# Hybrid attention and expert-retrieval block: where chunk 0's pair searches of heads 2 to 7 stand in the order of work

## The chip, the core and the metric

The kernel runs on one core of a Trainium2 chip. The metric is the device time of one execution in microseconds. The core's engines run side by side, each through its own list of instructions in strict order, and wait for one another by semaphores: TensorE (PE in the profile; its weight loads are PEld) multiplies, VectorE (DVE) and ScalarE (ACT) work on elements, GpSimd (POOL) issues the gathers, SyncE (SP) issues the plain loads and stores.

## What is computed

1024 tokens of 1024 features pass through one block: an RMS norm, a combined projection, stick-breaking attention beside a short gated convolution, an output projection with residual, and then, on another RMS norm, PEER: retrieval of single-neuron experts by product keys. The PEER part, of which the change moves a piece:

```python
q = (xc @ wq).reshape(PEER_CHUNK, PEER_HEADS, PEER_DK)        # 128 tokens, 8 heads
s1 = einsum('thd,hnd->thn', q[..., :D_HALF], keys[0])         # 128 scores a half
s2 = einsum('thd,hnd->thn', q[..., D_HALF:], keys[1])
v1, i1 = top_k(s1, 16)
v2, i2 = top_k(s2, 16)
cand = v1[..., :, None] + v2[..., None, :]                    # 256 pairs a head
best, pos = top_k(cand, 16)
idx = take(i1 * 128 + i2, pos)
g = softmax(best)
act = gelu(einsum('td,thkd->thk', xc, u_tab[idx]))            # 128 experts a token
out = einsum('thk,thkd->td', g * act, v_tab[idx])
```

A last residual and a final RMS norm follow.

## The kernel before

**Chunks and batches.** The tokens are eight chunks of 128, in BATCHES [[0], [1, 2], [3, 4, 5], [6, 7]] (line 34). What comes ahead of the experts of a batch, its *front*, is done for all its chunks at once: norm_x, turn_h and store_h bring the normed x into hT; 24 projection tiles (proj) are read out by store_proj, gate_h, conv_tap2 and conv_taps; then attention blocks, output projection, second norm; then 16 query tiles (query, store_query, key_scores, top_keys), one for each half of a head; and the pair searches. The experts of a chunk, its *groups*, gather 128 slots (8 heads by 16) of 128 rows of 8 KB each, from a table with u and v side by side, into a ring of eight slots. Chunk 0 has 32 groups of four slots.

**A group** has three parts. Part 0 lets POOL copy the group's indices (L728) and issue its gathers (L737), each once VectorE and TensorE are done with the slot's last content, and lets VectorE take the dots of its first two slots (L1134); part 1 the dots of the other two, and gelu on ScalarE (L776); part 2 the weights (L1143), the diagonal matrices of them on ScalarE (L780), the matmuls of diagonal by gathered row on TensorE (L959, for the first 512 columns), and the sums of the other columns on VectorE (L1154). In a *narrow* group TensorE takes two slots of four and VectorE sums the other two over all 1024 columns. In a *wide* group TensorE takes all columns (L963 as well) and VectorE sums nothing. narrow_groups() makes those groups narrow that stand between the projections and the output projection of a larger batch, wide_groups() makes those wide that follow the first pair search of the next batch.

**A pair search** (search(), line 87) of batch 0 takes two heads: pair_sums and top_pairs on VectorE, gate_start two steps later with gate_exp and two spreads on ScalarE, look_up, and experts, after which POOL may use the indices (s_exp, asked by found(c, h)). Its candidates lie in xn[:, 1] (big(0)), its spread values in acc[:, 1], and the candidates left after the first eight in left_pairs, a view of lb. lb is also the tile of attention blocks, and its first half, hcs, that of the projection tile hc. The key lists that it reads (tk(), line 449) lie in ocT, into which conv_taps of the next batch writes.

**The order** is one list, made by timeline() (line 194), that every engine follows for its part. For batch 0 it places front steps one after another, and from the step after the first experts on one part of a group of chunk 0 behind each step. From the last step of batch 0 on it places parts of chunk 0 one by one, and behind each as many steps of batch 1's front as the share of parts done asks for by the weights in COST; at the end of the chunk both are used up. The same is done for batch 2 beside chunks 1 and 2, and for batch 3 beside chunks 3 to 5. In the order before, part 1 of group 3 is the last that stands in batch 0's front; norm_x 1 stands behind (3, 2), norm_x 2 behind (4, 0), proj 0 of batch 1 behind (5, 0), the first attention block behind (10, 1), the first query behind (18, 0). Narrow groups are 6 to 16, wide ones 25 to 31. ScalarE changes its set of tables (L755) between steps in EXP_STEPS and gelu.

**Waits around the change.** load_x of batch 1 waits for the last key scores (TensorE then no longer reads hT) and for the norm of the chunk ahead, since both use xb[:, 0]. store_h of batch 1, which writes hT, waits on s_exp for the last search of chunk 0:

```python
elif name == "store_h":
    c, = args
    if c > 0:
        act.wait_ge(s_exp, found(BATCHES[batch_of(c)][0] - 1, PH - 1))
```

TensorE takes banks of PSUM in turn, six in all, and waits until the last holder's reader is done. SP loads weight tiles into eight slots, one as each is used up, and x and the spilled rows between them.

Of the kernel before, what the change touches and what calls it, by code (L numbers as in the profile page):

```python
# [24 lines left out]
P = 128  # L25
# [15 lines left out]
LISTS = 2 * PH  # L41
SLOTS = PH * TOPK
EARLY_PARTS = 1
PARTS = 3
BODIES = SLOTS // 8
RING = 8
# [54 lines left out]
def front_steps(bi):  # L101
# [64 lines left out]
    for t in range(LISTS):  # L166
        at(k, "pe", "query", bi, t)
        at(k + 2, "act", "store_query", bi, t)
        at(k + 3, "pe", "key_scores", bi, t)
        at(k + 4, "dve", "top_keys", bi, t)  # L170
        k += 1
        if bi == 0 and (t + 1) % (2 * hs) == 0:

            search(at, k + 4, chunks[0], t // 2 + 1 - hs)
    if bi > 0:
        k += 4
        for c in chunks:
# [2 lines left out]
                k += 4  # L180
    return [steps[i] for i in sorted(steps)]

COST = {"gate_h": 0.9, "conv_taps": 1.6, "att_soft": 0.8, "att_carry": 0.6, "gain_mix": 1.2, "add_mix": 1.3,
# [8 lines left out]
def timeline():  # L194
# [18 lines left out]
    for step in front_steps(0):  # L213
        out += phases(step)
        if known:
            for _ in range(EARLY_PARTS):
                if chunk0[early][0] < known:
                    out.append(("group", 0, *chunk0[early]))
                    early += 1
        for eng, name, *args in step:  # L220
            if name == "experts":
                if not known:
                    out.append(("front", "sp", "load_chunk", 0))
                known = (args[1] + heads_per_search(0)) * TOPK // group_of(0)
    steps = {bi: front_steps(bi) for bi in range(1, len(BATCHES))}
    total = {bi: sum(weight(bi, s) for s in st) for bi, st in steps.items()}

# [3 lines left out]
    for c in range(CHUNKS):  # L231
        busy = next((bi for bi, (a, b) in span.items() if a <= c < b), None)
        if busy is None:
            out.append(("body", c, 0, 1))
            if c > 0:
                out += [("front", "act", "final_root", c - 1),
                        ("front", "dve", "final_scale", c - 1), ("front", "sp", "store_y", c - 1)]
            if c + 1 < CHUNKS:
                out.append(("front", "sp", "load_chunk", c + 1))
            out.append(("body", c, 1, BODIES - 2))  # L240
            out.append(("body", c, BODIES - 1, 1))
        else:
            a, b = span[busy]
            ahead = early * group_of(0) if a == 0 else 0
            for g in range(groups_of(c)):
                for part in range(PARTS):
                    done = (c - a) * SLOTS * PARTS + (g * PARTS + part + 1) * group_of(c) - ahead
                    if done <= 0:
                        continue
                    out.append(("group", c, g, part))  # L250
                    goal = total[busy] * (done + 0.01) / ((b - a) * SLOTS * PARTS - ahead)
                    while nxt[busy] < len(steps[busy]) and spent[busy] < goal:
                        if part == 1 and dve_time(steps[busy][nxt[busy]]) > LONG_STEP:
                            break
                        spent[busy] += weight(busy, steps[busy][nxt[busy]])
                        out += phases(steps[busy][nxt[busy]])
                        nxt[busy] += 1
                if g == (groups_of(c) // 4 if c + 1 < b else groups_of(c) * 7 // 8):
                    out.append(("front", "sp", "load_chunk", c + 1))
                if g == 0 and c > 0:  # L260
                    out += [("front", "act", "final_root", c - 1)]
                if g == groups_of(c) // 32 and c > 0:
                    out += [("front", "dve", "final_scale", c - 1), ("front", "sp", "store_y", c - 1)]
            if c + 1 == b:
                while nxt[busy] < len(steps[busy]):
                    out += phases(steps[busy][nxt[busy]])
                    nxt[busy] += 1
# [77 lines left out]
def build(nc, x, w_in, w_out, wq, keys, uv, cols_in, g_ffn, g_fin, out):  # L345
# [43 lines left out]
    with ExitStack() as ctx:  # L389
# [19 lines left out]
        rs = sb("rs", [P, 512])  # L409
        ab = sb("ab", [P, 2, 512])  # L410
        srch = sb("srch", [P, 10 * 4 * TOPK])
        idx = sb("idx", [P, KEEP, SLOTS], U32)
        gate = sb("gate", [P, KEEP, SLOTS])
        cur_idx = sb("cur_idx", [P, RING], U32)
# [33 lines left out]

        def tk(c, half, what, h=None):
            lc = BATCHES[batch_of(c)].index(c)  # L450
            o = lc * 4 * SLOTS + (2 * half + what) * SLOTS
            v = oflat[:, o:o + SLOTS]
            if h is not None:
                v = v[:, h * TOPK:(h + 1) * TOPK]
            return v
# [1 line left out]

        NPAIR = FULL_ROWS * TOPK + TOPK - FULL_ROWS
        REGION = 4 * TOPK * TOPK
        left_pairs = lb[:, :, :].rearrange("p a t -> p (a t)")  # L460
        n4 = 4 * TOPK
        best, pos = srch[:, 0:n4], srch[:, n4:2 * n4].bitcast(U32)
        pos_ab = srch[:, 2 * n4:4 * n4].bitcast(U32)
# [285 lines left out]
        def _(act):  # L749
# [33 lines left out]
            def front(name, args):  # L783
# [14 lines left out]
                    nc.scalar.activation(xb[:, 1, :], xb[:, 0, :], ACT.Copy, scale=st[:, 2:3]).then_inc(s_hn, 1)  # L798
                elif name == "store_h":
                    c, = args  # L800
                    if c > 0:
                        act.wait_ge(s_exp, found(BATCHES[batch_of(c)][0] - 1, PH - 1))
                    for k in range(KD):
                        u = ("turn_h", c, k // 4)
                        if k % 4 == 0:
# [296 lines left out]
        def _(dve):  # L1102
# [55 lines left out]
            def front(name, args):  # L1158
# [142 lines left out]
                elif name == "top_pairs":  # L1301
                    c, h0, first = args
                    heads = []
                    for i in (first, first + 1):
                        o = i * TOPK
                        heads.append((big(c)[0][:, i * NPAIR:(i + 1) * NPAIR],
                                      left_pairs[:, i * NPAIR:(i + 1) * NPAIR], best[:, o:o + TOPK],
                                      pos[:, o:o + TOPK]))
                    for cv, left, v, ix in heads:
                        ins = nc.vector.max(out=v[:, 0:8], in_=cv)  # L1310
# [131 lines left out]
```

## Time and profile before

| | us |
|---|---|
| median of 3 runs | 3209.47 |
| lowest, highest | 3203.84, 3215.98 |
| profiled execution, device time | 3206.89 |
| its span in the profile | 3204.9 |
| PE busy (7374 matmuls) | 2382.0, 74% |
| DVE busy | 2484.7, 78% |
| ACT busy | 998.2, 31% |
| POOL busy | 1522.2, 47% |
| moved by DMA | 1209.13 MB, 377 GB/s over the span |

Busy time is what instructions took by the profile; idle time of an engine matters only where it sets the end. The granted clock of TensorE was 0.869 of full speed as a mean. The chunks end at line 1394, whose eight instances lie between 644.6 and 3198.1 us. Times in the timelines are microseconds from the start of the span.

### The profile page before, as it was taken

The numbers are of one execution on the slowest core, as the hardware profiler recorded it, in microseconds if no ns is written. First come the engines' busy times: TensorE is split into PE (matmuls) and PEld (weight loads), VectorE is DVE, ScalarE is ACT, GpSimd is POOL, SyncE is SP. The second block draws the span as 40 slices with busy tenths as digits, with TensorE's granted clock in tenths as the row PEclk, the third lists the DMA queues.
The fourth block names the chain that finished last, engine by engine and source line by source line (L and its number), as shares of the span: only waits on it lengthen the run. The fifth ranks groups of instructions, "written<-read, shape, count | busy, mean of one in ns | idle before, by whom it ended". The sixth has DMA issues, their size and how long they took to land.

```text
span 3204.9 us, 28933 instructions
## 1 busy us (share of the span) xinstructions
PE 2382.0 (74%) x7374; PEld 1260.0 (39%) x7374; DVE 2484.7 (78%) x5530; ACT 998.2 (31%) x2280; POOL 1522.2 (47%) x1488
## 2 busy tenths in 40 slices
PE   8659887679889887776877877777687755555655
PEld 7538454246545444222654433334333311111111
DVE  1566769966898879888677888869977688878887
ACT  2131521331465411234115756412122221112112
POOL 0132332433443433555545545544455567776775
PEclk9879988889898998898988999979888987777777
DMA  6879699899987999999999999999999999999998
GB/s 243 306 303 364 237 368 371 335 358 406 359 340 304 403 382 356 349 387 378 419 419 401 381 368 407 401 420 415 379 394 417 417 422 422 422 421 422 422 422 353
DMA packets 184027, 1209.13 MB, mean 377 GB/s; under 512 B 20560, under 2 KB 20560, under 8 KB 52432
## 3 DMA queue, kind: packets, MB, share of 16 engines
q0 software_dynamic: 147456, 1073.81, 82.9%
q1 hardware_dynamic: 36432, 133.73, 10.9%
q8 instruction: 56, 0.92, 0.1%
q14 instruction: 83, 0.68, 0.1%
HBM read 1194.87 MB, written 12.58 MB: 377 GB/s over the span
## 4 chain that ended last, share of the span: by engine, by line
DVE 32%; PE 26%; DMA 23%; ACT 11%; issue 6%; POOL 2%; POOLq 0%; DVEq 0%; SPq 0%; ACTq 0%
DMA ring<-in_uv,cur_idx 21%; DVE ring L1134 14%; PE vacc L959 8%; PE bank L997 7%; DVE acc L1154 6%; ACT L755 4%; PE bank L1065 4%; PE bank L993 2%; ACT g_ge L776 2%; DMA xn_scratch<-xb 1%; ACT diag L780 1%; POOL ring L737 1%; DVE lt L1271 1%; DVE ocT L1281 1%; PE o_ps L963 1%
## 5 line engine op out<-in xcount | busy, mean ns | idle before, releaser
L959 PE MATMUL vacc<-ring,diag 128*128 128x512 f32 x1886 | 1174.2, 749 | 727.0 <-ACT diag L780 726.5
L737 POOL DMA_INDIRECT ring<-in_uv,cur_idx x1024 | 1194.0, 1166 | 1045.4 <-PE vacc L959 463.1
L1134 DVE CUSTOM_DVE_ANT_0 ring<-ring,xn 128x1024 f32<-128x1024 f32 x1024 | 1228.5, 1220 | 254.2 <-DMA ring<-in_uv,cur_idx 252.3
L959 PEld LDWEIGHTS vacc<-ring,diag 128*128 128x128 f32 x1886 | 394.7, 226 | 1375.3 <-ACT diag L780 1031.5
L1154 DVE SCALAR_TENSOR_TENSOR acc<-ring,g_w,acc 128x512 f32<-128x512 f32 (+1 forms) x840 | 674.4, 803 | 39.7
L728 POOL COPY cur_idx<-idx 128x2 uint32<-128x2 uint32 (+2 forms) x448 | 326.2, 728 | 613.2 <-DVE acc L1154 467.2
L776 ACT ACTIVATE g_ge<-dots 128x2 f32<-128x2 f32 (+1 forms) x448 | 91.3, 204 | 1666.7 <-DVE dots L1134 1666.1
L780 ACT ACTIVATE diag<-ident,g_w 128x128 f32<-128x128 f32 x943 | 324.0, 393 | 127.0 <-DVE g_w L1143 127.0
L997 PE MATMUL bank<-hT,wpool 128*128 128x256 f32 (+2 forms) x1280 | 289.9, 385 | 1.4 <-ACT hT L807 1.4
L997 PEld LDWEIGHTS bank<-hT,wpool 128*128 128x128 f32 x1280 | 223.3, 195 | 75.7 <-issue 18.4
L1076 PE MATMUL bank<-hT,wpool 128*128 128x256 f32 (+2 forms) x1024 | 240.5, 391 | 1.4 <-ACT hT L889 1.4
L755 ACT ACT_TABLE_LOAD x187 | 239.9, 1283 | 4.1 <-PEq L1420 0.8
L1143 DVE TENSOR_TENSOR g_w<-g_ge,gate 128x2 f32<-128x2 f32 (+1 forms) x448 | 71.9, 160 | 186.0 <-ACT g_ge L776 185.9
L963 PE MATMUL o_ps<-ring,diag 128*128 128x512 f32 x368 | 205.4, 642 | 0.0
L1076 PEld LDWEIGHTS bank<-hT,wpool 128*128 128x128 f32 x1024 | 180.4, 200 | 48.3 <-issue 4.6
L963 PEld LDWEIGHTS o_ps<-ring,diag 128*128 128x128 f32 x368 | 77.2, 210 | 101.9 <-issue 101.9
L1008 PEld LDWEIGHTS bank<-qT,kT 64*128 64x128 f32 x576 | 73.8, 199 | 54.4 <-issue 45.5
L1008 PE MATMUL bank<-qT,kT 64*128 64x128 f32 x576 | 87.2, 297 | 3.3 <-ACT ab L858 3.3
L1134 DVE DVE_READ_ACCUMULATOR2_ANT dots<- 128x1 f32 x1024 | 83.7, 82 | 0.0
L1042 PEld LDWEIGHTS o_ps<-ab,vN 128*64 128x64 f32 x576 | 63.1, 140 | 45.9 <-issue 39.9
L1042 PE MATMUL o_ps<-ab,vN 128*64 128x128 f32 x576 | 79.7, 284 | 0.7 <-ACT ab L858 0.7
L1024 PE MATMUL bank<-rs,neg_one 128*128 128x512 f32 x112 | 64.1, 655 | 19.3 <-DVE rs L1223 14.6
(129 smaller groups left out, 1606.3 us busy)
## 6 DMA issues: line engine op xcount, KB each, us to landing
wpool<-in_w_in SPq DMA_DIRECT2D x96, 512.0 KB, 7.8
wpool<-in_peer_wq SPq DMA_DIRECT2D x64, 512.0 KB, 8.5
wpool<-in_w_out SPq DMA_DIRECT2D x32, 512.0 KB, 7.8
ring<-in_uv,cur_idx POOLq DMA_INDIRECT x1024, 11.2
xb<-in_x SPq DMA_DIRECT2D x15, 512.0 KB, 8.1
x_scratch<-xb SPq DMA_DIRECT2D x8, 512.0 KB, 10.6
xn_scratch<-xb SPq DMA_DIRECT2D x8, 512.0 KB, 12.6
xn<-xn_scratch SPq DMA_DIRECT2D x8, 512.0 KB, 8.7
```

What stands on the lines that cost most here:

```text
L728: nc.gpsimd.tensor_copy(cur_idx[:, sl], idx[:, c % KEEP, bass.ds(i * RING + q * group_of(c), group_of(c))])\
L737: nc.gpsimd.indirect_dma_start(ring[:, s, :], None, uv, bass.IndirectOffsetOnAxis(ap=cur_idx[:, s:s + 1], axis=0))\
L755: nc.scalar.preload_act_table_set(name)
L776: nc.scalar.activation(g_ge[:, sl], dots[:, sl], ACT.Gelu_apprx_tanh).then_inc(s_gge, 1)
L780: nc.scalar.activation(diag[:, q * group_of(c) + s, :], ident[:, :], ACT.Copy, scale=g_w[:, q * group_of(c) + s:q * group_of(c) + s + 1]). ...
L959: ins = nc.tensor.matmul(vacc[:, :], diag[:, q * group_of(c) + s, :], ring[:, q * group_of(c) + s, D:D + PE_COLS], start=first and s == 0, ...
L963: ins = nc.tensor.matmul(o_ps[:, :], diag[:, q * group_of(c) + s, :], ring[:, q * group_of(c) + s, D + PE_COLS:2 * D], start=first_wide an ...
L997: ins = nc.tensor.matmul(b[:, 0:T], w[:, k * P:(k + 1) * P], hT[:, k, 0:T], start=k == 0, stop=k == KD - 1)
L1008: ins = nc.tensor.matmul(b[:, i * P:(i + 1) * P], kT[rows, i, kb * P:(kb + 1) * P], qT[rows, i, span(c)], start=i == 0, stop=False, skip_g ...
L1076: ins = nc.tensor.matmul(b[:, 0:T], w[:, k * P:(k + 1) * P], hT[:, k, 0:T], start=k == 0, stop=k == KD - 1)
L1134: ins = nc.vector.tensor_tensor_reduce(out=ring[:, s, 0:D], in0=ring[:, s, 0:D], in1=xn[:, c % 2, :], scale=1.0, scalar=0.0, op0=ALU.mult, ...
L1154: nc.vector.scalar_tensor_tensor(out=acc[:, c % 2, lo:D], in0=ring[:, s, D + lo:2 * D], scalar=g_w[:, s:s + 1], in1=acc[:, c % 2, lo:D], o ...
```

## The change

Only the first search of chunk 0 (heads 0 and 1) stays in batch 0's front. The other three are taken out of it and are placed by timeline() among the groups of chunk 0 that stand beside batch 1's front: own_places() gives the four steps of the search of head h to the places behind (g, 2), (g + 1, 0), (g + 1, 2) and (g + 2, 0) with g = 3, 5 and 7. So that batch 1's front may run beside them, three things no longer share memory: chunk 0's key lists get a tile of their own, lists_own, in place of ocT; the candidates left lie in big(c)[1] (for chunk 0 acc[:, 1], for later chunks the second part of hT) in place of lb; and store_h of batch 1 waits for the last key scores of batch 0 (s_full), not for its last search. In batches 2 and 3 store_h still waits for the last search of the batch ahead, and for its key scores.

```diff
+OWN_FIRST = 3
...
-        if bi == 0 and (t + 1) % (2 * hs) == 0:
-
-            search(at, k + 4, chunks[0], t // 2 + 1 - hs)
+        if bi == 0 and t + 1 == 2 * hs:
+
+            search(at, k + 4, chunks[0], 0)
...
+def own_search(h):
+
+    steps = {}
+
+    def at(k, eng, *phase):
+        steps.setdefault(k, []).append((eng, *phase))
+
+    search(at, 0, 0, h)
+    return [steps[i] for i in sorted(steps)]
+
+
+def own_places():
+
+    hs, places = heads_per_search(0), {}
+    for h in range(hs, PH, hs):
+        g = OWN_FIRST + h - hs
+        for i, step in enumerate(own_search(h)):
+            places.setdefault((g + (i + 1) // 2, 0 if i % 2 else 2), []).append(step)
+    return places
...
+    own = own_places()
+    assert min(own) >= chunk0[early][:2]
...
                     out.append(("group", c, g, part))
+                    if c == 0:
+                        for step in own.pop((g, part), []):
+                            out += phases(step)
...
+        lists_own = sb("lists_own", [P, 4 * SLOTS])
...
-            o = lc * 4 * SLOTS + (2 * half + what) * SLOTS
-            v = oflat[:, o:o + SLOTS]
+            o = (2 * half + what) * SLOTS
+            v = lists_own[:, o:o + SLOTS] if c == 0 else oflat[:, lc * 4 * SLOTS + o:lc * 4 * SLOTS + o + SLOTS]
...
-        left_pairs = lb[:, :, :].rearrange("p a t -> p (a t)")
...
-                    if c > 0:
-                        act.wait_ge(s_exp, found(BATCHES[batch_of(c)][0] - 1, PH - 1))
+                    bi = batch_of(c)
+                    if bi > 0:
+                        act.wait_ge(s_full, use_no[("key_scores", bi - 1, LISTS - 1)] + 1)
+                    if bi > 1:
+                        act.wait_ge(s_exp, found(BATCHES[bi - 1][-1], PH - 1))
...
-                                      left_pairs[:, i * NPAIR:(i + 1) * NPAIR], best[:, o:o + TOPK],
+                                      big(c)[1][:, i * NPAIR:(i + 1) * NPAIR], best[:, o:o + TOPK],
```

## Rows read from the trace of the kernel before

**Rows 1.** The page: the span in 40 slices, busy tenths
```profile
DMA  6879699899987999999999999999999999999998
```

**Rows 2.** Busy time by stage of chunk 0 (first row names the columns)
```profile
core 0: us, PE busy (x) PEld busy (x) DVE busy (x) ACT busy (x) POOL busy (x), PEclk, DMA share, GB/s
...
146.00:201.00 55.00, 23.48 (x38) 9.77 (x38) 52.62 (x169) 17.53 (x39) 17.13 (x18) 0.69 0.74 284
201.00:220.00 19.00, 7.76 (x26) 4.42 (x25) 7.44 (x14) 10.33 (x28) 5.38 (x5) 0.73 0.70 291
220.00:314.00 94.00, 94.00 (x474) 79.66 (x472) 51.46 (x90) 12.62 (x37) 28.00 (x29) 1.00 0.94 365
314.00:440.00 126.00, 100.31 (x361) 55.18 (x360) 90.00 (x135) 57.30 (x98) 38.37 (x36) 0.86 0.70 270
440.00:520.00 80.00, 77.33 (x336) 59.51 (x335) 65.81 (x240) 12.71 (x40) 23.73 (x25) 0.98 1.02 418
520.00:645.00 125.00, 78.22 (x176) 35.17 (x174) 112.34 (x378) 39.21 (x76) 47.12 (x50) 0.82 0.86 335
```

**Rows 3.** Line 1394, the final sum of a chunk: all eight, and chunk 6's
```profile
L1394 DVE TENSOR_TENSOR acc<-vacc,acc x8: 675/685/692, 644.6 to 3198.1; 128x512 f32<-128x512 f32 x8
...
2879.73 0.69 DVE L1394 TENSOR_TENSOR acc<-vacc,acc 128x512 f32<-128x512 f32 x1 [2.73 <-PE vacc L959]
```

**Rows 4.** VectorE's timeline: start us, us, instruction, idle before
```profile
135.87 1.23 DVE L1134 CUSTOM_DVE_ANT_0 ring<-ring,xn 128x1024 f32<-128x1024 f32 x1 [5.74 <-DMA ring<-in_uv,cur_idx]
...
159.46 1.21 DVE L1134 CUSTOM_DVE_ANT_0 ring<-ring,xn 128x1024 f32<-128x1024 f32 x1
...
175.03 1.21 DVE L1134 CUSTOM_DVE_ANT_0 ring<-ring,xn 128x1024 f32<-128x1024 f32 x1
...
177.31 0.18 DVE L1379 TENSOR_REDUCE gs<-srch 128x2 f32<-128x32 f32 x1
...
181.38 1.22 DVE L1134 CUSTOM_DVE_ANT_0 ring<-ring,xn 128x1024 f32<-128x1024 f32 x1
...
183.68 0.18 DVE L1330 TENSOR_TENSOR srch<-srch 128x32 f32<-128x32 f32 x1
...
184.33 0.15 DVE L1143 TENSOR_TENSOR g_w<-g_ge,gate 128x4 f32<-128x4 f32 x1
...
187.55 0.69 DVE L1353 TENSOR_TENSOR xn<-acc,iota 128x1024 bf16<-128x1024 bf16 x1
...
190.35 1.22 DVE L1134 CUSTOM_DVE_ANT_0 ring<-ring,xn 128x1024 f32<-128x1024 f32 x1
```

**Rows 5.** POOL's timeline: copies of the indices of groups 1 and 2
```profile
129.69 0.20 POOL L728 COPY cur_idx<-idx 128x4 uint32<-128x4 uint32 x1
...
151.77 0.69 POOL L728 COPY cur_idx<-idx 128x4 uint32<-128x4 uint32 x1 [16.39 <-DVE acc L1154]
```

**Rows 6.** Tile ring from 120 to 260 us: issue to landing
```profile
DMA to landing us min/median/max: 5.6/10.2/22.0
```

**Rows 7.** ScalarE's timeline: norm_x 1, norm_x 2, diagonals of group 6
```profile
198.64 1.06 ACT L795 ACTIVATE xb<-xb 128x1024 f32<-128x1024 f32 x1
...
210.90 1.06 ACT L795 ACTIVATE xb<-xb 128x1024 f32<-128x1024 f32 x1 [6.28 <-DMA xb<-in_x]
...
245.12 0.68 ACT L780 ACTIVATE diag<-ident,g_w 128x128 f32<-128x128 f32 x2
```

**Rows 8.** TensorE's timeline: turn_h 2, proj 0, group 6, first attention
```profile
213.84 1.97 PE L978 MATMUL bank<-ident,xb 128*128 128x128 f32 x8 [11.06 <-ACT xb L798]
...
220.48 7.07 PE L997 MATMUL bank<-hT,wpool 128*128 128x256 f32 x32
...
251.66 1.88 PE L959 MATMUL vacc<-ring,diag 128*128 128x512 f32 x4
...
314.23 2.05 PE L1008 MATMUL bank<-qT,kT 64*128 64x128 f32 x16
```

**Rows 9.** Waits from 220 to 315 us: who waited for whom, us in total, times, longest
```profile
POOL ring L737 <- PE vacc L959: 43.3, 7, 13.1
```

## The prediction

> **What bounds the kernel now.** I read the page's header and slices first [rows 1], then one table of stages [rows 2], then the waits and the engines' timelines of the stages that the edit touches, and last the stages that it leaves alone.
>
> The slices [rows 1] show DMA at 9 tenths nearly everywhere from the eleventh slice on: once a chunk's gathers run beside little else, the transfers set the time. The exceptions lie early. By stages [rows 2], the 522 us from the first gather to the end of chunk 0 have DMA at 0.84 on average, and it isn't the same engine that is full in each part. From 146 to 201 VectorE is busy 52.6 of 55 us, with TensorE at 23.5 and DMA at 0.74. From 201 to 220 nothing is full. From 220 to 314, batch 1's projections, TensorE is busy 94.0 of 94 us and VectorE only 51.5. From 314 to 440, the attention of batch 1, no engine is full (DVE 90 of 126, DMA 0.70). From 440 to 520 DMA is full (1.02) with TensorE at 77 of 80. From 520 to 645 VectorE is at 112 of 125. So ahead of the projections VectorE is the bound and TensorE is idle; within them it is the other way round. The change moves VectorE work from the one to the other.
>
> Chunk 0 ends with its final sum, the first of the eight on line 1394, at 644.6 us [rows 3]. After it nothing of the order changes: I followed timeline() for both versions, and every step from chunk 1's first group on is the same. The question is how much earlier than 644.6 that sum comes.
>
> **What the edit does to the order.** In the order before, batch 0's front ends with the search of heads 6 and 7, in front of part 1 of group 3; load_x 1 and norm_x 1 follow part 2 of group 3, and proj 0 of batch 1 follows part 0 of group 5. After, the front ends with top_keys 15, in front of part 0 of group 2; norm_x 1 follows part 1 of group 2, norm_x 2 stands ahead of part 0 of group 3, and proj 0 follows part 2 of group 3. The searches of heads 2, 4 and 6 start behind parts (3,2), (5,2) and (7,2), in four steps each. Attention starts behind (9,1) where it was (10,1). The share of parts per front step is worked out anew from what is left, so the queries start behind (17,1), not (18,0), and the last top_keys of batch 1 stands behind (23,2) in both.
>
> **Part 1, ahead of the projections.** One search costs VectorE: experts of one with pair_sums and top_pairs of the next 4.07 us (177.31 to 181.38), gate_start 0.65 (183.68 to 184.33), look_up 2.80 (187.55 to 190.35) [rows 4]; 7.5 us in all. Of the three, the first one's pair_sums, top_pairs and gate_start, 4 us, lay in idle time (VectorE waited 5.74 us for the first gathered row at 135.87, and again before the next ones [rows 4]), which leaves 3 x 7.5 - 4.0 = 18.5 us out of a stretch, 146.5 to 199, in which VectorE never rested over 0.4 us at a time. With it gone I walk VectorE's queue: the dots of group 0 end at 146.5 as before (they wait for DMA); a top_keys (1.5 us), the weights and rows of group 0 (3.3), a top_keys: group 1's dots start at about 153, not at 159.46 [rows 4]. Dots 2.3, top_keys, dots, top_keys, rows, top_keys: group 2's start at about 165, not 175.03 [rows 4]. Its second half may wait for DMA: its gathers are issued when group 0's rows are done, 2.7 us earlier than before, when POOL's copy of their indices came at 151.77 [rows 5], and a gather takes 10.2 us to land (median) and up to 22.0 [rows 6]. I put the end of group 2's dots at 170, against 183.7.
>
> Then the chain of norms. Before: norm_x 1 at 198.64 behind a table load; its end lets SP load chunk 2's x, 9.3 us; norm_x 2 at 210.90; turn_h 2 at 213.84; group 4's matmuls; proj 0 at 220.48 [rows 7, 8]. After: norm_x 1 stands right behind the gelu of group 2, at 170 + 1.5 = 171.5, ends at 174.4; x lands 9.3 later at 183.7; norm_x 2 takes 2.9, turn_h 2 is done at 187.7. ScalarE was held by norm_x 2, so group 3's gelu comes at 188, its store_h 2 (2.2 us) now stands ahead of the diagonals, and these end at 191.5; TensorE multiplies group 3 until 195.2. Proj 0 starts at about 195, so 25 us earlier. Group 4 is not done by then: before it was.
>
> The two loads of ScalarE's tables that the new order adds (the planner's line has 31 changes of set in chunk 0 for 29) stand beside the projections, where ScalarE is busy 12.6 of 94 us [rows 2]: nothing.
>
> **Part 2, the projections.** Between proj 0 (220.48) and the first attention matmul (314.23) lie 93.75 us without a gap on TensorE: 24 tiles, one group with four matmuls in 3.44 us and four narrow groups at 1.72 us of work (the row that carries two starts 1.88) [rows 8]. After, five groups lie there as well, all narrow, since narrow groups begin at group 4 and not 6: 1.7 us less, 92.0 us. Attention then starts at 195.2 + 92 = 287.2, so 27 us earlier.
>
> What hides the three searches here: VectorE has 94 - 51.5 = 42.5 us to spare, most of it in four waits for a gate tile; they take 22.5. In its queue the searches stand ahead of some groups' weights, and TensorE waits for diagonals. Before, the diagonals of group 6 start at 245.12 on ScalarE and their matmuls at 251.66 [rows 7, 8], which is 6.5 us of slack (this row of four; the other three have 5.9 to 6.6). A search's longest single step is 3.4 us, and in the new order each group's matmuls have at least two projection tiles (6.9 us) after the last thing of TensorE that the group's weights wait for. If that cover were gone a search would cost its 7.5 us. The weights are loaded as before, one tile when one is used up; DMA carries 365 GB/s here of the 418 that it does in the full stage [rows 2]: no new wait, with little to spare. store_h's new wait is for the key scores that load_x 1 waits for as well, ahead of norm_x 1 and turn_h 1, so it is past whenever it is reached. On ScalarE gate_exp stands ahead of a store_proj, and waits for gate_start: six banks stand between that and TensorE. acc[:, 1] takes the candidates that lb took: same instructions. SP issues load_x 1 when the last key score is done in both orders, well ahead of its use; POOL is held only by slots, as the searches are done a group or more ahead of the gathers that need their indices.
>
> A rule that speaks against part 2: a row copy of POOL took 0.69 us beside VectorE's row sums, and 0.19 us without them [rows 5]. The Trainium skill (SBUF — State Buffer, SBUF: two separate sides) has GpSimd share one pair of ports with VectorE under an exclusive lock, taken by some of its forms; the look_ups with two SBUF inputs would then hold up the five groups' copies, 0.5 us each, 2.5 us on the way to a gather. The two copies agree with it. By that the sum would be 2.5 us less gain at most, and by the rows nothing, as POOL waits 43.3 us for TensorE in this stage anyway [rows 9].
>
> **Part 3, what comes behind.** Batch 1's attention, queries and searches are unchanged, but one more group of chunk 0 is left: 22.3, not 21.3. Its price: wide groups (where TensorE takes all rows) start at group 24 rather than 25, so the added group is a wide one in VectorE's account. In the stretch from the last queries on there are two thirds of a group more: 5.6 us of VectorE work, less 3.1 us for the rows of group 24 (four at 0.752 [rows 4]) that go to TensorE: 2.5 us if VectorE is the bound (it is busy 90% there). One third goes into the attention stage, where nothing is full. Against that, a group at pure DMA rate costs 9.9 us: chunk 7 has 32 of them in 318.4 us, from 2879.73 to 3198.1 [rows 3], where DMA stands at 9 tenths or more [rows 1]. Ends: 0 (all of it in the attention's gaps) and 10; I take 6, between the VectorE price and the DMA price, as DMA is at 0.86 in that stretch.
>
> **Sum.** -27 + 6 = -21 us. The profiled execution took 3206.89 us, 1.99 over its span of 3204.9; it would take 3185.9. The median of the runs is 2.6 us above it, so the predicted median is 3188.5, say 3189. An effect under 0.5% (16 us) can hardly be told from none in this kernel.
>
> **Rivals.**
> *All of it stays.* The extra group disappears in the attention stage (DMA 0.70): -27, 3182. For: 36 us of VectorE and 26 of TensorE are idle there [rows 2]. Against: the waits there are chains through three engines, which don't shorten with free time. 0.13.
>
> *Half is given back.* The projections start 20 and not 25 us earlier, as group 2's rows land 5 us later than I put them (15 us after their issue, within the 22.0 of [rows 6]); DMA, at 0.94 in the projections already [rows 2], becomes their bound, and the third of a group that is added there, 1.4 MB at 365 GB/s, costs 3.8; the extra group costs the DMA price. -20 - 1.7 + 3.8 + 9.9 = -8: 3201. 0.30.
>
> *The other side: VectorE's queue holds TensorE.* The mechanism is one: a look_up waits for ScalarE's spread, which stands behind a store_proj and so behind TensorE; VectorE's queue behind it holds a group's dots and weights, TensorE reaches that group before its diagonals, its slots come free late, and the next gather's 10.2 us [rows 6] are no longer covered. Each of three searches then costs 7.5 + 10.2 = 17.7 us, 53 in all: -27 + 6 + 53 = +32, 3241. It decides once a group's weights slip by over 6.5 us, and the change is slower than before once the three cost over 21 us together, 7 us each. For: VectorE takes its work strictly in order, and 6.5 us is less than one search. Against: the slack above. 0.05.
>
> *It doesn't do what it says*: the searches weren't what held batch 1, but the norms (TensorE waits 11.06 us for norm_x 2 [rows 8]), so that little moves: -5 to +5, 3209. Against: VectorE's full stretch ahead of them. 0.04.
>
> **Chances.** The forecast's own case, a gain of 16 to 26 us, 0.48; the rivals as above. Faster by over 0.5% are the forecast's case and the first rival, less a little for noise: 0.59. Within 0.5%: the second and the last: 0.36. Slower by over 0.5%: the third: 0.05. Range: from 3178 (-27 and 4 us of scatter) to 3207, which takes in the second rival and leaves out the slower one.
>
> **What would show it.** Part 1: group 1's and 2's first dots at 153 and 165 us; first matmul of line 997 for batch 1 at about 195. Part 2: no idle of TensorE between it and line 1008's first matmul for batch 1 near 287, and VectorE busy 75 of 92 us. Part 3: the first instruction of line 1394 near 624, and the seven distances between its eight instances as before. Wrong if TensorE shows waits for L780 within the projections, if chunk 0 ends after 636, or if a later chunk changes its length.

## The result, and the profile after

| | before, us | changed, us |
|---|---|---|
| median | 3209.44 (14 runs) | 3200.13 (14 runs) |
| lowest, highest | 3203.84, 3215.98 | 3194.41, 3204.57 |
| profiled execution, its span | 3204.9 | 3198.7 |

The ratio is 0.997, with a 95% interval of 0.9961 to 0.9979: faster by 9.3 us, or 0.3%, where 21 us were forecast. The median lies in the stated range, but 11.7 us of the forecast gain did not come, and the result is one within 0.5%, not the gain of over 0.5% that I took for likeliest.

The slices of the changed kernel's page show a fuller third slice than [rows 1], 9 tenths for 7, and 8 for 9 in the fourth:

```profile
DMA  6898698889888999999999999999999999999998
```

The stages of chunk 0, cut where the changed kernel has them (columns as named in the first row), answer to [rows 2]:

```profile
core 0: us, PE busy (x) PEld busy (x) DVE busy (x) ACT busy (x) POOL busy (x), PEclk, DMA share, GB/s
146.00:192.00 46.00, 25.27 (x54) 12.19 (x55) 38.46 (x107) 19.98 (x52) 18.64 (x18) 0.73 0.92 356
192.00:284.00 92.00, 92.00 (x469) 78.85 (x467) 70.05 (x177) 22.78 (x49) 26.76 (x27) 1.00 0.94 363
284.00:420.00 136.00, 103.83 (x376) 57.52 (x375) 95.13 (x143) 57.93 (x100) 43.41 (x41) 0.86 0.75 289
420.00:523.00 103.00, 89.13 (x374) 66.60 (x373) 90.86 (x339) 16.67 (x52) 33.09 (x34) 0.95 0.98 401
523.00:633.00 110.00, 68.60 (x138) 28.45 (x136) 87.50 (x280) 36.52 (x67) 41.90 (x43) 0.83 0.82 321
```

The stretch ahead of the projections is 46 us and not 74, and DMA is at 0.92 in it, not at 0.74 and 0.70. In the projections TensorE is still full, and VectorE has gone from 51.5 to 70.1 us. Up to here the change does what it was forecast to do. The last row is the one to look at: 110 us for the pair searches of batch 1 beside the last groups, in which no engine is near full (VectorE 87.5 of 110). The last row of [rows 2] is not its counterpart, as it begins ahead of the last key lists of batch 1. From the first pair search of batch 1, at 546.19, the kernel before has the same work in 99 us:

```profile
546.20:645.00 98.80, 64.58 (x128) 26.93 (x128) 87.51 (x280) 36.52 (x67) 37.94 (x40) 0.81 0.83 327
```

TensorE's timeline of the changed kernel: start us, us, instruction, idle before. It answers to [rows 8]; line 1008 is turn_h 2, 1027 a projection tile, 989 a group, 1038 the first attention block:

```profile
182.49 1.10 PE L1008 MATMUL bank<-ident,xb 128*128 128x128 f32 x8 [2.30 <-ACT xb L825]
186.36 6.04 PE L989 MATMUL vacc<-ring,diag 128*128 128x512 f32 x8 [2.77 <-ACT diag L807]
192.23 7.07 PE L1027 MATMUL bank<-hT,wpool 128*128 128x256 f32 x32
...
209.62 1.88 PE L989 MATMUL vacc<-ring,diag 128*128 128x512 f32 x4
...
279.01 1.88 PE L989 MATMUL vacc<-ring,diag 128*128 128x512 f32 x4
280.72 3.62 PE L1027 MATMUL bank<-hT,wpool 128*128 128x256 f32 x16
284.27 2.05 PE L1038 MATMUL bank<-qT,kT 64*128 64x128 f32 x16
291.07 3.78 PE L989 MATMUL vacc<-ring,diag 128*128 128x512 f32 x4 [4.75 <-ACT diag L807]
```

Proj 0 stands at 192.23 (220.48 before), attention starts at 284.27 (314.23), and between the two the five groups go without one wait for diagonals. ScalarE's timeline, for [rows 7]; line 822 opens the two norms, 803 is gelu, 837 store_h 2, 807 the diagonals of group 3:

```profile
171.03 1.06 ACT L822 ACTIVATE xb<-xb 128x1024 f32<-128x1024 f32 x1
...
179.55 1.06 ACT L822 ACTIVATE xb<-xb 128x1024 f32<-128x1024 f32 x1 [2.18 <-DMA xb<-in_x]
...
183.75 0.20 ACT L803 ACTIVATE g_ge<-dots 128x4 f32<-128x4 f32 x1
183.86 2.16 ACT L837 ACTIVATE hT<-bank,cols 128x128 f32<-128x128 f32 x8
185.86 1.31 ACT L807 ACTIVATE diag<-ident,g_w 128x128 f32<-128x128 f32 x4
```

The end of chunk 0 answers to [rows 3]:

```profile
L1424 DVE TENSOR_TENSOR acc<-vacc,acc x8: 672/686/692, 632.7 to 3191.9; 128x512 f32<-128x512 f32 x8
```

It comes at 632.7, 11.9 us sooner, though attention had started 30.0 us sooner. Eighteen of thirty are gone again: seven by the first pair search of batch 1 (523.18 for 546.19, a lead of 23.0), where the forecast had put 6 for the extra group, and eleven in the stretch behind it, for which it had nothing. The remaining chunks take 2559.3 us, from 632.65 to 3191.93, against 2553.5. Such a difference can't be told from scatter: the profiles of all kernels here whose order behind chunk 0 is this one lie between 2553.5 and 2568.7 us.

Most of the eleven is seen in VectorE's timeline of the last group, 31. Line 1164 are dots (the first of two, and later the last two), 1360 opens gate_start, 1383 opens look_up, 1173 are the weights, 1422 and 1424 the final sum:

```profile
608.37 1.22 DVE L1164 CUSTOM_DVE_ANT_0 ring<-ring,xn 128x1024 f32<-128x1024 f32 x1
...
611.19 0.22 DVE L1360 TENSOR_TENSOR srch<-srch 128x64 f32<-128x64 f32 x1
...
614.16 1.23 DVE L1383 TENSOR_TENSOR hT<-hT,iota 128x2048 bf16<-128x2048 bf16 x1 [2.07 <-ACT hT L942]
615.41 1.22 DVE L1387 TENSOR_TENSOR hT<-hT,srch 128x2048 bf16<-128x2048 bf16 x1
...
618.51 1.23 DVE L1164 CUSTOM_DVE_ANT_0 ring<-ring,xn 128x1024 f32<-128x1024 f32 x1
...
621.16 0.16 DVE L1173 TENSOR_TENSOR g_w<-g_ge,gate 128x4 f32<-128x4 f32 x1 [0.27 <-ACT g_ge L803]
...
632.04 0.69 DVE L1422 TENSOR_TENSOR acc<-o_ps,acc 128x512 f32<-128x512 f32 x1 [10.07 <-PE o_ps L993]
632.65 0.68 DVE L1424 TENSOR_TENSOR acc<-vacc,acc 128x512 f32<-128x512 f32 x1
```

Between the group's first dots at 608.37 and the last ones at 618.51 stands the look_up of chunk 2's last search, 4.3 us of work, and ahead of it a wait of 2.07 us for ScalarE's spread. The weights come at 621.16, and TensorE, which can't begin the group's matmuls without them, keeps the final sum waiting for 10.07 us. VectorE's waits in this stretch, who waited for whom, us in total, times, longest:

```profile
DVE acc L1422 <- PE o_ps L993: 10.1, 1, 10.1
DVE hT L1383 <- ACT hT L942: 6.2, 3, 2.1
```

Three of the four look_ups of batch 1 wait for a spread. The first does not, as its gate_start stands one part further ahead of it. Before, the last look_up stood behind part 2 of the group, and the final sum waited 2.65 us (from the kernel before, where line 1392 is the first half of that sum):

```profile
643.98 0.69 DVE L1392 TENSOR_TENSOR acc<-o_ps,acc 128x512 f32<-128x512 f32 x1 [2.65 <-PE o_ps L963]
```

Why it moved is in the planner. It issues a front step while the share of steps done is under the share of parts done. The searches of chunk 0 aren't batch 1's steps, but they took parts with them: batch 0's front now holds 7 parts and not 11, the share is spread over 89 parts and not 85, and so most steps fall at another part. Look_up costs 3.8 in the planner's table, and a step over 2.0 isn't issued behind part 1. In the order before it came due behind part 1 and was held until part 2; now it comes due behind part 0 and goes there. It happens in groups 25, 27, 29 and 31.

### The profile page after: what moved, and what is told of

Same layout as the page of the kernel before. It is cut to its first block, busy times and chain, and to the rows that moved or that the text cites. A ratio compares the mean times of both kernels' runs of the same rounds, so it can differ in the third digit from the quotient of the medians.

```text
span 3198.7 us, 28936 instructions
## 1 busy us (share of the span) xinstructions
PE 2380.9 (74%) x7378; PEld 1262.1 (39%) x7378; DVE 2484.5 (78%) x5526; ACT 1000.9 (31%) x2280; POOL 1525.8 (48%) x1488
## 4 chain that ended last, share of the span: by engine, by line
DVE 31%; PE 26%; DMA 24%; ACT 11%; issue 6%; POOL 2%; POOLq 0%; DVEq 0%; SPq 0%; ACTq 0%
DMA ring<-in_uv,cur_idx 22%; DVE ring L1164 14%; PE vacc L989 9%; PE bank L1027 7%; DVE acc L1184 6%; PE bank L1095 3%; ACT L782 3%; PE bank L1023 2%; ACT g_ge L803 2%; DMA xn_scratch<-xb 1%; PE o_ps L993 1%; ACT diag L807 1%; POOL ring L764 1%; DVE lt L1301 1%; DVE g_w L1173 1%
```

## The experiments

Each was timed beside the kernel before on the same chip; the medians of the kernel before were 3208.7 to 3209.7 in the three sets.

### The four look_ups back behind part 2

```diff
                         if part == 1 and dve_time(steps[busy][nxt[busy]]) > LONG_STEP:
                             break
+                        if c == 0 and part == 0 and any(ph[1] == "look_up" for ph in steps[busy][nxt[busy]]):
+                            break
```

> The changed kernel, but chunk 0's four look_ups of batch 1 may not stand behind part 0 of a group, so that they go behind part 2 of groups 25, 27, 29 and 31, where the kernel before has them. Theory A (place): the changed order has each look_up between a group's two halves of dots, so the group's weights come some 6.5 us later (4.6 of work, 2.06 of waiting for ScalarE's spread), and in the last group nothing hides it. Then chunk 0 ends at 624 us and not 632.7, and the kernel takes 7 to 9 us less than the changed one: 17 us under the kernel before. Rival B (amount): what is lost behind the last query is the price of one more group of gathers there; then chunk 0 ends at 631 to 634 and the time stays at 9 us under the kernel before.

Measured: 3185.64 us, ratio 0.9925 (0.9912 to 0.9937), 24 us under the kernel before and 14.5 under the changed one. Chunk 0 ends at 620.5. Theory A held, and the effect is larger than it said; rival B's 631 to 634 and unchanged time did not come. The stretch that was 110 us, from the first pair search of batch 1 to the end of chunk 0 (columns as above):

```profile
523.00:621.00 98.00, 68.26 (x140) 28.42 (x138) 87.92 (x284) 36.55 (x67) 39.79 (x43) 0.86 0.88 345
```

98 us with the same VectorE work, 87.9 us against 87.5: its idle time went from 22.5 to 10.1. Group 31 in this kernel (line 1166 dots, 1175 weights, 1385 look_up, 1424 and 1426 the final sum):

```profile
605.26 1.23 DVE L1166 CUSTOM_DVE_ANT_0 ring<-ring,xn 128x1024 f32<-128x1024 f32 x1
...
609.55 0.08 DVE L1166 DVE_READ_ACCUMULATOR2_ANT dots<- 128x1 f32 x1
...
612.06 0.16 DVE L1175 TENSOR_TENSOR g_w<-g_ge,gate 128x4 f32<-128x4 f32 x1 [1.29 <-ACT g_ge L805]
612.19 1.22 DVE L1385 TENSOR_TENSOR hT<-hT,iota 128x2048 bf16<-128x2048 bf16 x1
...
619.89 0.69 DVE L1424 TENSOR_TENSOR acc<-o_ps,acc 128x512 f32<-128x512 f32 x1 [2.65 <-PE o_ps L995]
620.49 0.68 DVE L1426 TENSOR_TENSOR acc<-vacc,acc 128x512 f32<-128x512 f32 x1
```

Weights at 612.06, 6.8 us behind the first dots, where it was 12.8; look_up runs while TensorE multiplies, and the sum waits 2.65 us. The four places account for what the stretch had lost: chunk 0 ends 12.2 us sooner than in the changed kernel. The loss is not spread evenly over the four groups. Up to group 29 the two kernels start their groups within 0.8 us of one another; at the first dots of group 31 the changed one is 3.1 us behind (608.37 for 605.26), and the other 9.1 are lost within group 31.

### The same in the kernel before, the other way

```diff
-                    while nxt[busy] < len(steps[busy]) and spent[busy] < goal:
+                    while nxt[busy] < len(steps[busy]) and (spent[busy] < goal or c == 0 and part == 0 and any(
+                            ph[1] == "look_up" for ph in steps[busy][nxt[busy]])):
```

> The kernel before, with nothing changed but those four look_ups, which are put directly behind gate_start of their search, between the two halves of the dots of groups 25, 27, 29 and 31, as the changed kernel has them. Theory A: chunk 0 ends 7 to 10 us later than 644.6 and the kernel is slower by as much (0.25%). Rival B: no change, within 1.5 us.

Measured: 3226.9 us, ratio 1.0048 (1.0033 to 1.0063), 17 us slower. Four steps of a few us, each moved by two thirds of a group, are worth 17 us in a kernel in which nothing else is changed. It is not quite the mirror image of the first experiment, as here gate_start stands right ahead of all four look_ups: VectorE waits for the spread four times, 8.3 us in all, where the changed kernel has three waits and 6.2 us. The final sum waits 9.1 us, and chunk 0 ends at 653.1, 8.5 later. Rival B is out as the reason for what is lost.

### The memory part alone

```diff
+        lists_own = sb("lists_own", [P, 4 * SLOTS])
...
-            v = oflat[:, o:o + SLOTS]
+            o = (2 * half + what) * SLOTS
+            v = lists_own[:, o:o + SLOTS] if c == 0 else oflat[:, lc * 4 * SLOTS + o:lc * 4 * SLOTS + o + SLOTS]
...
-                    if c > 0:
-                        act.wait_ge(s_exp, found(BATCHES[batch_of(c)][0] - 1, PH - 1))
+                    bi = batch_of(c)
+                    if bi > 0:
+                        act.wait_ge(s_full, use_no[("key_scores", bi - 1, LISTS - 1)] + 1)
+                    if bi > 1:
+                        act.wait_ge(s_exp, found(BATCHES[bi - 1][-1], PH - 1))
...
-                                      left_pairs[:, i * NPAIR:(i + 1) * NPAIR], best[:, o:o + TOPK],
+                                      big(c)[1][:, i * NPAIR:(i + 1) * NPAIR], best[:, o:o + TOPK],
```

> The kernel before with the memory part of the change alone: lists_own, candidates left in big(c)[1], store_h waiting for the key scores; the searches stay where they were, and so does every other step. All theories: within 2 us of the kernel before, chunk 0 ends at 644 to 646. If it isn't, part of the 9 us comes from the memory and not from the order.

Measured: 3207.58 us, ratio 0.9999 (0.9989 to 1.0009): nothing. Its profile has chunk 0 end at 640.6, outside what I had expected by 3.4 us, with the same order as the kernel before and 644.6 there; the time doesn't follow. So a time of one profile can be off by some 4 us at this point, and the 11.9 us that the changed kernel gains by its profile and the 9.3 of the medians don't contradict each other.

### The last look_up alone

```diff
+                        if c == 0 and part == 0 and any(ph[1:] == ("look_up", 2, 4) for ph in steps[busy][nxt[busy]]):
+                            break
```

> The changed kernel with only the last look_up (second half of chunk 2's heads) put back behind part 2 of group 31. Theory A with the loss in the last group alone, since only there no later group hides it: as good as with all four put back, chunk 0 ends at 624 to 626. Theory A with a loss in every one of the four groups: a quarter of it, chunk 0 ends at 630. Rival B: 632.7.

Measured: 3193.89 us, ratio 0.9952 (0.9939 to 0.9965), so 6.2 us under the changed kernel; chunk 0 ends at 629.1. The end of chunk 0 is the one that theory A gave for a loss in every group; but its profile is that of an execution of 3206.48 us, the slowest of the five, and the interval of the ratio overlaps that of the changed kernel (0.9961 to 0.9979), so the 6.2 us are no sharp figure. VectorE's waits from 526 us to the end of chunk 0:

```profile
DVE acc L1424 <- PE o_ps L995: 5.6, 1, 5.6
DVE ring L1166 <- DMA ring<-in_uv,cur_idx: 4.6, 4, 1.4
DVE hT L1385 <- ACT hT L944: 4.1, 2, 2.1
```

With the three others still early, dots wait longer for their rows (4.6 us against 1.8 in the changed kernel over the same stretch). In group 31 two of these waits, 1.36 and 1.21 us, stand ahead of its last dots. The weights come 8.6 us behind the first dots, not 6.8 as in the first experiment, and TensorE, which there went from group 30 to group 31 without a stop, stood idle and came back slowly (991 is a group's matmul; what this costs is told in the last section):

```profile
618.34 2.08 PE L991 MATMUL vacc<-ring,diag 128*128 128x512 f32 x2 [4.43 <-ACT diag L809]
```

So part of what the early look_ups of the groups ahead cost shows in the last group, and the four don't cost a quarter each. That group 29's late weights free its slots late, and that the ring of eight slots hands this on, would explain the waits for rows; that was argued, not tried by itself.

### gate_start sooner, look_ups left where they are

```diff
-                    while nxt[busy] < len(steps[busy]) and spent[busy] < goal:
+                    while nxt[busy] < len(steps[busy]) and (spent[busy] < goal or c == 0 and part == 2 and any(
+                            ph[1] == "gate_start" for ph in steps[busy][nxt[busy]])):
```

> The changed kernel with the look_ups left behind part 0, but gate_start and the spreads of the last three searches one part sooner (behind part 2 of groups 26, 28 and 30), so that ScalarE is done when look_up comes. It takes away the three waits of 2.06 us and leaves the late weights. If the waits are the cost, 6 us and more less than the changed kernel: 3194 and chunk 0 ends at 626 or sooner. If the late weights and the matmuls behind them are (the last sum waits 10.07 us for TensorE), 3197 to 3200, and that wait stays at 8 to 10 us.

Measured: 3192.44 us, ratio 0.9949 (0.9934 to 0.9963), 7.7 us under the changed kernel; chunk 0 ends at 621.0 in a profile that was 2.4 us ahead from the first group on. VectorE's waits from 526 us on:

```profile
DVE acc L1423 <- PE o_ps L994: 8.9, 1, 8.9
DVE g_w L1174 <- ACT g_ge L804: 2.4, 9, 0.3
```

The three waits for the spread are gone and brought their 6 us and a little more. The wait for TensorE at the end stayed. So of the 14.5 us some half (7.7) went with the waits between gate_start and look_up, which part 1's dots cover in the order before. The rest, 6.8 us to the first experiment's 3185.64, goes with look_up itself ahead of the weights or with the new place of gate_start, as both still differ. The shares are rough: the interval of this ratio touches that of the changed kernel (0.9961 to 0.9979), and by the ends of chunk 0, each set back by its profile's lead, the waits are some 9 us and the rest some 3.5. I had set the two causes against one another; that the waits cost is shown, and that they aren't all of it rests on the wait of 8.9 us that stayed and on the smaller of the two differences.

### The searches ahead of the projections, the rest as changed

```diff
+        ahead = {2: [(2, 1), (2, 2), (2, 2), (2, 2)], 4: [(3, 0), (3, 0), (3, 1), (3, 1)],
+                 6: [(3, 1), (3, 2), (3, 2), (3, 2)]}[h]
...
-            places.setdefault((g + (i + 1) // 2, 0 if i % 2 else 2), []).append(step)
+            places.setdefault(ahead[i], []).append(step)
```

> The changed kernel with the same three searches placed ahead of proj 0: behind parts (2,1) to (3,2). Norms, projections and everything behind stand as in the changed kernel. If the gain of the projections' earlier start is VectorE's time (my step), the 18 to 22 us of search work come back: proj 0 at 205 to 212 us and not 192.3, and the kernel within 5 us of the one before. If it is the earlier place of the two norms, proj 0 stays below 198 and the kernel at 3200.

Measured: 3211.45 us, ratio 1.0006 (0.9997 to 1.0015). Proj 0 starts at 202.29, by TensorE's timeline (991 a group, 1029 a projection tile):

```profile
196.73 5.72 PE L991 MATMUL vacc<-ring,diag 128*128 128x512 f32 x8 [13.40 <-ACT diag L809]
202.29 7.07 PE L1029 MATMUL bank<-hT,wpool 128*128 128x256 f32 x32
```

That is outside both windows of the expectation: 10 us of the 28 come back and 18 don't. The 10 are what the searches cost behind the norms, where they hold the dots and weights of group 3: TensorE waits 13.40 us for its diagonals. The 18 are not the norms' place alone. In this order, too, no search of heads 2 to 7 stands ahead of norm_x 1, which begins at 170.47 (line 824 there; 171.03 in the changed kernel, 198.64 in the kernel before):

```profile
170.47 1.06 ACT L824 ACTIVATE xb<-xb 128x1024 f32<-128x1024 f32 x1
```

Of these 28 us, 14.3 are there already at the gelu of group 2 (183.79 before, 169.51 in the changed kernel), with VectorE's queue ahead of it the shorter for the searches; the rest comes from the norm's place behind group 2's gelu and not group 3's. No run has the norms sooner with the searches left where they were, so how the 18 divide was not tried. In the time, searches behind norm_x 1 but ahead of the projections cost 11.3 us against the changed kernel, more than all that the change gains.

### That order with the look_ups late

The two edits above together.

> The kernel with the searches ahead of proj 0 (3211.45 us) and the four look_ups of chunk 0 behind part 2, as in the kernel that gave 3185.64. If the two effects are independent, the look_ups give 14.5 us here too: 3197, chunk 0 ends at 630.6. What is left to the kernel before (12 us) is then what batch 1's earlier norms and projections are worth alone, and what is left to 3185.64 (11 us) what moving the searches is worth alone. If the look_ups only cost together with the moved searches, 3205 or more.

Measured: 3197.5 us, ratio 0.9966 (0.9954 to 0.9977); chunk 0 ends at 631.8. The effects add up as expected. From the kernel before on: norms and projections sooner, with the searches between norm_x 1 and proj 0, 11.4 us; the searches' move from there into the projections 11.9, to 3185.64; the look_ups' displacement +14.5, to 3200.13.

### Threefold top_pairs in the moved searches

```diff
+                    for again in range(3 if c == 0 and h0 > 0 else 1):
```

(The body of top_pairs stands in the loop; it computes the same three times.)

> The changed kernel with top_pairs done three times over in each of the three moved searches: 2 x 2.9 x 3 = 17 us more of VectorE work among the projections, nothing else. My step says that VectorE has 20 us to spare there after the searches' 22.5 and that diagonals have 6 us of slack: attention starts at 284 to 287 (284.3), time within 3 us of the changed kernel, 3200. The rival of VectorE's queue holding TensorE: attention starts 10 to 17 us later and the kernel takes as much more, 3212.

Measured: 3194.31 us, ratio 0.9964 (0.995 to 0.9978), whose interval overlaps that of the changed kernel. The median is 5.8 us under the changed kernel's and so outside the 3 us that I had allowed, on the fast side; the profile is 2.2 us ahead from the first group on. A kernel with more work and a smaller median shows how far the medians of five or six runs can be trusted here: differences of 6 us are at their edge. Attention starts at 281.6, where 284 to 287 was expected; from proj 0 at 189.53 it is the 92.0 us of the changed kernel. The projections, in this kernel from 190 to 281 us:

```profile
190.00:281.00 91.00, 91.00 (x465) 78.08 (x464) 85.20 (x262) 22.29 (x49) 25.69 (x26) 1.00 0.94 362
```

VectorE is busy 85.2 of 91 us and TensorE 91.0: fifteen more microseconds of VectorE work don't show in TensorE's stretch, and the rival in which VectorE's queue holds TensorE is out even at almost twice the searches' cost.

### Two more, for a better kernel

```diff
-                        if c == 0 and part == 0 and any(ph[1] == "look_up" for ph in steps[busy][nxt[busy]]):
+                        if part == 0 and any(ph[1] == "look_up" for ph in steps[busy][nxt[busy]]):
```

> The changed kernel with no look_up behind part 0 of any group, in chunks 2 and 5 as well: besides the four of chunk 0 (which gave 24 us under the kernel before) three more move. If a look_up between the halves costs in any chunk, 1 to 4 us more: 3182 to 3185. If it only costs where gate_start stands right ahead of it and where the group is wide and the last, nothing: 3185.6.

Measured: 3188.08 us, ratio 0.9946 (0.9932 to 0.9959). Three more look_ups moved, in chunks 2 and 5, give nothing that shows.

```diff
                     goal = total[busy] * (done + 0.01) / ((b - a) * SLOTS * PARTS - ahead)
+                    if c == 0:
+                        goal *= 1.03
```

> The changed kernel with the four look_ups late and the share of batch 1's front due beside chunk 0 raised by 3%, so that the last search stands behind group 30 and group 31 has nothing between its parts. If the end of a chunk costs because VectorE and TensorE finish one after the other in its last group, chunk 0 ends 3 to 5 us earlier than 620.5 and the time is 3181 to 3183. If only the place within a group counts, no change: 3185.6.

Measured: 3193.64 us, ratio 0.9954 (0.9938 to 0.997); chunk 0 ends at 620.4, so where it did, though group 31 had nothing between its parts. The expectation missed; by the ratio the kernel is slower than with the look_ups alone late (0.9912 to 0.9937). For the end of chunk 0 the trace has a reason. The last two dots of group 31 wait for their rows (0.61 and 1.22 us), TensorE stands idle 4.89 us ahead of the group's matmuls, and the final sum waits 9.82 us for them (993 is a group's matmul):

```profile
610.50 2.07 PE L993 MATMUL vacc<-ring,diag 128*128 128x512 f32 x2 [4.89 <-ACT diag L811]
```

Why the median is 8 us higher stays open, as chunk 0 ends no later. The version with the four look_ups late, 3185.64 us, has the smallest median; from the one before this (3188.08) it can't be told apart.

## Why the prediction was wrong

**The order.** I wrote that every step from chunk 1's first group on is the same, which holds, and for chunk 0 I listed where each stage of batch 1 begins. The step that failed is in part 3: "Batch 1's attention, queries and searches are unchanged". Their work is; their places within the groups aren't. I had both lists and compared the heads of the stages, at one of which (the last top_keys behind (23, 2) in both) they even agree. The four look_ups that moved by two parts cost 14.5 us by the first experiment and 17 by the same move in the kernel before. They weren't in the sum, nor in a rival.

**Part 1** was undersized by 3 us: 25 forecast, 28.2 measured. Group 1's and 2's dots stand at 152.5 and 164.8, where I had 153 and 165, and group 2's ended at 169.5 for 170. The rest is x of chunk 2: it was there 5.6 us after the end of norm_x 1, where I had taken 9.3, so norm_x 2 began at 179.55 and not at 183.7. What I hadn't separated is how much of this the searches hold behind norm_x 1 (10 us), how much ahead of it, and how much is the norms' own place.

**Part 2** held to the first decimal: 92.0 us forecast, 284.27 - 192.23 = 92.04 measured, with no wait of TensorE, and threefold top_pairs show that the slack was there. VectorE was to be busy 75 us in it and was 70; 3.3 us of the first moved search (its pair_sums and top_pairs) stand ahead of proj 0. Four of the five copies of POOL still took 0.69 us in this stage, with no trace in TensorE's timeline, so the rule of the Trainium skill on the shared ports (SBUF — State Buffer, SBUF: two separate sides) had no bearing on the sum.

**Part 3, the extra group**: 6 us forecast. With the look_ups in place chunk 0 ends 24.1 us sooner than before after a lead of 29.3 at attention's start, so 5.2 by these two profiles. Against the profile of the memory part alone, whose order is that of before, with attention at 312.75 and the end of chunk 0 at 640.6, it is about 8. The size was right within the scatter. (The price of 0.752 us for a row of group 24 stands in no row that the prediction names; four such row sums, from 184.19 on, took 3.11 us in the changed kernel.)

So with the look_ups where they were, the forecast sum of -21 us would have met -24 measured. The half-given-back rival named 3201, and the time is there, but by luck and not by its ways: the projections didn't start late, DMA didn't bound them, and the extra group didn't cost 9.9.

**The signs.** I had named "chunk 0 ends after 636" as a sign of error; it ended at 632.7 for 624 forecast, between the two. The other sign, a later chunk that changes its length, can't be read from one profile: chunk 1 took 432.1 us for 427.9, but from 427.9 to 432.3 in the kernels here, 430.4 in the one with the order of before.

## What to carry to other kernels

When an order of work is made by a planner that spreads one list over another by shares, any edit that changes a total can move every later step. Compare the two orders step by step to their end, above all for long steps of the engine that is nearly full, before costing the edit. And where in this kernel a group's work goes from one engine to the next, what stands between the group's parts isn't the same as what stands behind them: in the last group 4.3 us of VectorE work and 2.1 of waiting ahead of the weights cost their own time and some of TensorE's, and behind the weights the work ran while TensorE multiplied.

## What the runs showed that I had not expected

The end of chunk 0 came later by more than the delay of its last weights, since TensorE had been idle and came back at the lower clock. Its timeline in the changed kernel for group 31 (columns as above), and below it the same time in two windows (columns as in the windows above):

```profile
621.81 2.08 PE L989 MATMUL vacc<-ring,diag 128*128 128x512 f32 x2 [8.61 <-ACT diag L807]
623.68 1.92 PE L993 MATMUL o_ps<-ring,diag 128*128 128x512 f32 x2
...
627.09 1.48 PE L993 MATMUL o_ps<-ring,diag 128*128 128x512 f32 x2
628.41 1.02 PE L989 MATMUL vacc<-ring,diag 128*128 128x512 f32 x2
...
630.98 1.02 PE L993 MATMUL o_ps<-ring,diag 128*128 128x512 f32 x2
```

```profile
621.80:628.40 6.60, 6.59 (x8) 2.75 (x9) 0.18 (x1) 6.19 (x10) 0.96 (x1) 0.53 0.49 182
628.40:632.00 3.60, 3.60 (x11) 1.63 (x10) 0.00 (x0) 0.00 (x0) 1.85 (x2) 1.00 0.97 389
```

After 8.61 us of idleness the first four pairs of matmuls go at a granted clock of 0.53, which is about the lower of the two levels (1.2 of 2.4 GHz), and take 6.6 us; the last four go at the full one and take 3.4 us. The wait of 10.07 us is these two together. With the four look_ups late TensorE comes to the last group without a stop, and the same eight pairs take 7.0 us, from 612.72 to 619.69:

```profile
612.72 1.12 PE L991 MATMUL vacc<-ring,diag 128*128 128x512 f32 x2
```

So 3 us of the 9.1 that group 31 loses are the clock's. The stops of 4.43 and 4.89 us in the two experiments above ended the same way, with a first pair of 2.08 and 2.07 us.

And two profiles of one order, with different tiles behind it, differ by 4 us at the end of chunk 0 (644.6 and 640.6), while the medians agree within 2 us.
